# Sample attention on TensorE: score matmuls grouped by sequence and head half, value matmuls widened to both halves

## The chip, the cores and the metric

The kernel runs on one NeuronCore of a Trainium2 chip. The metric is the device time of one launch in microseconds (us), the median over the runs shown. A NeuronCore has TensorE (PE in the profile, with its weight loads listed apart as PEld), VectorE (DVE), ScalarE (ACT), GpSimd (POOL) and SyncE (SP, which here issues the DMAs).

## What is computed

The program is one inference step of a hybrid decoder layer: an input projection, RWKV-7 time mixing and NSA sparse attention side by side, a merge, a PEER expert lookup over 16384 experts, and a gated embedding. It serves 512 prompt tokens and 8 sample sequences of 8 new tokens each. The change touches one stage, the attention of the sample tokens over their cached rows. For one sequence, cut to what matters:

```python
q_pos = PAST_LEN + arange(8)                      # 8 heads in 2 kv groups of 4, HEAD_DIM 64
p_c = masked_softmax(qn . kc)                     # 63 compressed blocks
sel = top_k(importance(p_c), 16)                  # 16 of 17 blocks of 64 keys
p_s = masked_softmax(qr . [past keys of sel, new keys])   # 1024 past keys, 64 new ones
p_w = masked_softmax(qr . [window keys, new keys])        # 512 cached window keys, 64 new ones
o = (p_c . vc) * g0 + (p_s . v) * g1 + (p_w . v_win) * g2
```

## The kernel before

The layer is a series of stages. Each opens a block in which every engine gets its own instruction list, and the next stage begins when all engines have left the block. Inside a block the engines wait for each other on counting semaphores; each engine works its list in the written order.

`sample_attention_stage` handles the eight sequences in four groups of two (`g` = 0 to 3, `NG` = 4). In a group, the 128 partitions hold the query rows: 32 rows (4 heads by 8 tokens) for each of the four pairs of sequence `s` and kv half `kv`, at partition 32 * (2 * s + kv). The contraction of a score is over the 64 partitions `half` of one kv head. A score matmul therefore has 64 by 32 weights (the queries `qs`), and uses one of four positions of TensorE's array: rows 0-63 or 64-127 by `kv`, and a strip of 32 columns by the pair.

TensorE's list is: `scores(0)`, `importance(0)`, and then for each `g`: `scores(g+1)`, `turn_past(g)`, `importance(g+1)`, `turn_rest_and_mix(g)`.

- `scores(g)` waits for the group's cached rows (`landed`) and for the exponentials of the group before (`exps`). It multiplies six sets of keys for each of the four pairs: `cmp` (63 keys), `seln` and `winn` (64 each), `past0`, `past1` and `win` (512 each). That is 24 matmuls, then one for the gates (`grow`, line 1529). The loop over the names is the outer one; the four pairs are the inner ones. VectorE's `choose_blocks` waits for the whole step.
- `importance(g)` is one matmul, `turn_past(g)` twelve transposes of the weighted probabilities, and `turn_rest_and_mix(g)` three more.
- The mix in `turn_rest_and_mix(g)` (line 1564) accumulates values times probabilities over 15 slices of keys: 8 pages, 4 window chunks, new selected, new window, compressed. Each of the 15 slices takes four matmuls, with 64 columns of weights (`v[:, half]`) and 32 moving columns: 60 in a group.

VectorE's list is `choose_blocks(0)`, and for each `g`: `weigh(g)`, `choose_blocks(g+1)`, `take_out(g)`; `take_out` copies the mix result to `k.on`. ScalarE exponentiates the scores (`exp_cmp`, `exp_rest`) and copies transposes from PSUM to `PT`.

The cached rows of a group sit in one of three buffers (`CachedRows.SLOTS` = 3). Groups 0 to 2 are loaded ahead, during the prompt attention. For group 3, SyncE waits for `mixed` of group 0 and then issues the loads:

```python
for g in range(cached.SLOTS, NG):
    sp.wait_ge(e_at, step(PE, "mixed", g - cached.SLOTS))
    cached.load(sp, g)
```

`cached.load` issues two DMAs of window rows and then, in a loop, 16 page DMAs, each with a page number read from a table.

A float32 matmul of this program shows as two matmul instructions, and two weight loads, in the trace; a transpose shows as one. So `scores(g)` is 48 matmul instructions and two of the gates, and a mix is 120.

Of the kernel before, what the change touches and what calls it, by code (L numbers as in the profile page):

```python
# [27 lines left out]
P = 128  # L28
D_MODEL = 1024
KD = D_MODEL // P  # L30
SEQ = 512
DEC_BATCH = 8
DEC_SEQ = 8
TS = DEC_BATCH * DEC_SEQ
T = SEQ + TS
# [3 lines left out]
PAGES = PAST // PAGE  # L39
HD = 64  # L40
# [3 lines left out]
ZK = 18  # L44
# [6 lines left out]
CH = 64  # L51
# [1376 lines left out]
def sample_attention_stage(k, cached):  # L1428
# [8 lines left out]
    nc = k.nc  # L1437
    Z = k.z
    NG = DEC_BATCH // 2
    KEYS = dict(sel=(0, PAST), win=(PAST, WINDOW), seln=(PAST + WINDOW, TS), winn=(PAST + WINDOW + TS, TS),  # L1440
                cmp=(PAST + WINDOW + 2 * TS, CH - 1))
    with ExitStack() as ctx:
        kv_pages, wk, wv, landed = cached.pages, cached.win_k, cached.win_v, cached.landed
# [3 lines left out]
        PT = spare[:, 0:15 * P].rearrange("p (c q) -> p c q", q=P)  # L1447
# [16 lines left out]
        qs = k.sb(ctx, "qs", [P, 2, DEC_BATCH, 4 * DEC_SEQ])  # L1464
# [21 lines left out]
        past = k.ps[:, 0:2, :].rearrange("p b n -> p (b n)")  # L1486
        win, small = k.bank(2), k.bank(3)
        near = spare[:, 15 * P:15 * P + 3 * CH]

        parts = lambda t: (t[:, 0:CH - 1], t[:, CH:2 * CH], t[:, 2 * CH:3 * CH])  # L1490
        cmp, seln, winn = parts(near)
        isum, grow, mix = k.ps[:, 4, 0:CH - 1], k.ps[:, 4, 128:128 + NGATE], k.ps[:, 6, 0:P]
# [3 lines left out]
        @block.sync  # L1496
        def _(sp):
            for dst, name in tables:
                sp.dma_start(dst, k.d[name]).then_inc(loaded, 16)
# [4 lines that stand above are left out]
        @block.tensor  # L1504
        def _(pe):
            pe.wait_ge(loaded, 16 * len(tables))
            pe.wait_ge(packed, 2)
            def scores(g):
                b = g % cached.SLOTS
                pe.wait_ge(landed[b], (g // cached.SLOTS + 1) * 16 * (2 * PAGES + 2))  # L1510
                if g:

                    pe.wait_ge(s_at, step(S, "exps", g - 1))
                pcmp, pseln, pwinn = parts(small)
                for name in ("cmp", "seln", "winn", "past0", "past1", "win"):
                    for s in range(2):
                        seq = 2 * g + s
                        for kv in range(2):
                            half = slice(kv * HD, kv * HD + HD)
                            rows = slice(32 * (2 * s + kv), 32 * (2 * s + kv) + 32)  # L1520
                            page = PAGES * s
                            dst, keys = dict(
                                cmp=(pcmp, k.kc[half, seq, 0:CH - 1]), seln=(pseln, Z[half, ZK + 2, SEQ:T]),
                                winn=(pwinn, Z[half, ZK + 4, SEQ:T]), win=(win, wk[half, b, s, :]),
                                past0=(past[:, 0:512], kv_pages[half, b, page:page + 4, 0:P]),
                                past1=(past[:, 512:], kv_pages[half, b, page + 4:page + 8, 0:P]))[name]
                            nc.tensor.matmul(dst[rows, :], qs[half, int(name == "cmp"), seq, :], keys, start=True, stop=True)

                nc.tensor.matmul(grow, pick[:, g, :], k.gates[0:TS, 4, :], start=True, stop=True).then_inc(e_at, 1)

            def importance(g):
                pe.wait_ge(v_at, step(V, "pc", g))
                nc.tensor.matmul(isum, same[:], pc[:, 0:CH - 1], start=True, stop=True).then_inc(e_at, 1)

            def turn_past(g):
                pe.wait_ge(v_at, step(V, "weighted", g))
                if g:
                    pe.wait_ge(v_at, step(V, "out", g - 1))
                for n in range(12):
                    mm = nc.tensor.transpose(k.ps[:, 5 + n // 4, (n % 4) * P:(n % 4) * P + P], E[:, g % 2, n * P:(n + 1) * P],  # L1540
                                             k.ident[:])
                mm.then_inc(e_at, 1)

            def turn_rest_and_mix(g):
                pe.wait_ge(s_at, step(S, "laid1", g))
                for n, name in enumerate(("seln", "winn", "cmp")):
                    mm = nc.tensor.transpose(k.ps[0:KEYS[name][1], 5, n * P:n * P + P], probs(name, g), k.ident[:])
                mm.then_inc(e_at, 1)
                pe.wait_ge(s_at, step(S, "laid2", g))
                b = g % cached.SLOTS  # L1550
                for n in range(15):
                    for s in range(2):
                        if n < PAGES:
                            rows, v = slice(0, P), kv_pages[:, b, PAGES * s + n, P:2 * P]
                        elif n < PAGES + 4:
                            rows, v = slice(0, P), wv[:, b, s, n - PAGES, :]
                        elif n < PAGES + 6:
                            rows, v = slice(0, TS), (k.vs if n == PAGES + 4 else k.vw)[0:TS, 4, :]
                        else:
                            rows, v = slice(0, CH - 1), k.vc[0:CH - 1, 2 * g + s, :]  # L1560
                        for kv in range(2):
                            half = slice(kv * HD, kv * HD + HD)
                            at = CH * s + 32 * kv
                            mm = nc.tensor.matmul(mix[half, at:at + 32], v[:, half], PT[rows, n, at:at + 32],
                                                  start=n == 0 and s == 0, stop=n == 14 and s == 1)
                mm.then_inc(e_at, 1)

            scores(0)
            importance(0)
            for g in range(NG):  # L1570
                if g + 1 < NG:
                    scores(g + 1)
                turn_past(g)
                if g + 1 < NG:
                    importance(g + 1)
                turn_rest_and_mix(g)
# [1228 lines left out]
```

## Time and profile before

| | |
|---|---|
| time, median of 3 runs | 3261.48 us (3258.84 to 3268.35) |
| time of the profiled execution | 3268.35 us |
| its span in the trace | 3266.5 us |
| mean granted TensorE clock | 0.894 of full speed |
| TensorE busy, matmul / weight load | 2736.7 us / 2293.1 us |
| VectorE / ScalarE / GpSimd busy | 1463.0 us / 1012.3 us / 878.2 us |
| sample attention stage | about 1034.5 to 1134.3 us of the span |

The busy times are sums over a program with many stages, each with another limit, so they don't tell what one stage is worth. PEclk is the TensorE clock that was granted, as a share of 2.4 GHz; 0.50 is 1.2 GHz. Matmul instructions are pipelined: the duration of a single one is longer than the distance from its start to the start of the next, so rates are read from distances or from counts in a stretch.

### The profile page before, as it was taken

To read this page: it belongs to the slowest core of one execution; us is meant where nothing else is said; L and a number is where in the kernel's file an instruction comes from. 1 tells how busy PE (TensorE), PEld (TensorE's weight loads), DVE (VectorE), ACT (ScalarE), POOL (GpSimd) and SP (SyncE) were. 2 spreads that over 40 slices of the span, in tenths; PEclk is the share of its full clock that TensorE was granted. 3 is DMA by queue.
4 is the path that set the end of the run, shared out by engine and by line. 5 is a ranking of instruction groups with operands and counts; after the bars stand their busy time and mean duration, and the time that the engine had idled before them with its cause. 6 is when DMAs were issued, how large, how long until landed. Compare 5 with 4: busy or idle time off the path is not lost. (4 is left out here: it accounts for less than half of the span.)

```text
span 3266.5 us, 52655 instructions
## 1 busy us (share of the span) xinstructions
PE 2736.7 (84%) x20687; PEld 2293.1 (70%) x20687; DVE 1463.0 (45%) x3240; ACT 1012.3 (31%) x1840; POOL 878.2 (27%) x782
## 2 busy tenths in 40 slices
PE   5984877596796599869999978699989999999968
PEld 5983775585564498769999978466666667666647
DVE  3226442202563432347899955233433344344333
ACT  2102110111242202013443366344434444444431
POOL 0000000000000000000011175477656777767600
PEclk8976997698587699989999999799989999999979
DMA  3200000221310222016555535788978988989822
GB/s 104 83 18 6 4 4 34 99 59 59 104 36 5 65 77 77 26 52 208 186 186 185 187 137 197 270 303 313 316 277 286 324 318 320 328 290 325 300 86 69
DMA packets 204509, 516.23 MB, mean 158 GB/s; under 512 B 32002, under 2 KB 99074, under 8 KB 202306
## 3 DMA queue, kind: packets, MB, share of 16 engines
q1 hardware_dynamic: 147970, 345.18, 31.5%
q0 software_dynamic: 56320, 167.98, 14.7%
q8 instruction: 156, 2.56, 0.3%
q14 instruction: 63, 0.52, 0.0%
HBM read 466.27 MB, written 50.92 MB: 158 GB/s over the span
## 5 line engine op out<-in xcount | busy, mean ns | idle before, releaser
L2006 POOL TENSOR_TENSOR wide<-wide,sif 128x2048 f32<-128x2048 f32 (+1 forms) x10 | 52.8, 5279 | 1816.3 <-DVE wide L2122 1816.3
L2257 POOL DMA_INDIRECT dots<-dots,place x320 | 348.2, 1088 | 250.3 <-PE ps L2311 111.3
L1871 PE MATMUL ps<-h_hi,u_hi 128*128 128x320 f32 x1024 | 321.6, 314 | 8.4 <-DVE u_lo L2028 8.2
L2283 PE MATMUL ps<-h_hi,u_hi 128*128 128x256 f32 x1024 | 302.1, 295 | 23.5 <-issue 11.7
L1871 PE MATMUL ps<-h_lo,u_hi 128*128 128x320 f32 x1024 | 317.6, 310 | 0.0
L1871 PE MATMUL ps<-h_hi,u_lo 128*128 128x320 f32 x1024 | 317.4, 310 | 0.0
L2283 PE MATMUL ps<-h_lo,u_hi 128*128 128x256 f32 x1024 | 295.0, 288 | 20.9 <-issue 20.3
L2283 PE MATMUL ps<-h_hi,u_lo 128*128 128x256 f32 x1024 | 295.0, 288 | 16.3 <-issue 16.1
L2261 POOL DMA_INDIRECT v_row<-in_peer_v,expert x240 | 272.9, 1137 | 73.2 <-issue 73.2
L2283 PEld LDWEIGHTS ps<-h_hi,u_hi 128*128 128x128 f32 x1024 | 198.1, 193 | 105.3 <-issue 88.4
L2392 DVE TENSOR_TENSOR v_lo<-v_raw,v_hi 128x1024 fp32r<-128x1024 f32 x128 | 157.1, 1227 | 252.3 <-ACT v_hi L2341 137.6
L2028 DVE TENSOR_TENSOR u_lo<-u_raw,u_hi 128x1024 fp32r<-128x1024 f32 x128 | 180.2, 1408 | 118.6 <-ACT u_hi L1932 117.6
L2295 PE MATMUL ps<-v_hi,w_hi 128*128 128x512 f32 x512 | 217.8, 425 | 12.2 <-issue 11.2
L2283 PEld LDWEIGHTS ps<-h_lo,u_hi 128*128 128x128 f32 x1024 | 199.1, 194 | 27.2 <-issue 21.9
L2283 PEld LDWEIGHTS ps<-h_hi,u_lo 128*128 128x128 f32 x1024 | 199.3, 195 | 23.2 <-issue 22.7
L320 PE MATMUL ps<-h_hi,w_hi 128*128 128x288 f32 x768 | 167.3, 300 | 54.4 <-DVE w_lo L306 54.4
L2295 PE MATMUL ps<-v_hi,w_lo 128*128 128x512 f32 x512 | 206.1, 403 | 7.7 <-issue 7.5
L2295 PE MATMUL ps<-v_lo,w_hi 128*128 128x512 f32 x512 | 208.0, 406 | 3.9 <-issue 3.6
L2387 DVE TENSOR_TENSOR u_lo<-u_raw,u_hi 128x1024 fp32r<-128x1024 f32 x128 | 156.9, 1227 | 113.0 <-ACT u_hi L2334 72.3
L1871 PEld LDWEIGHTS ps<-h_hi,u_hi 128*128 128x128 f32 x1024 | 193.6, 189 | 11.5 <-DVE u_lo L2028 10.9
L1871 PEld LDWEIGHTS ps<-h_lo,u_hi 128*128 128x128 f32 x1024 | 193.5, 189 | 0.0
L1871 PEld LDWEIGHTS ps<-h_hi,u_lo 128*128 128x128 f32 x1024 | 193.3, 189 | 0.0
(457 smaller groups left out, 5643.3 us busy)
## 6 DMA issues: line engine op xcount, KB each, us to landing
u_raw<-in_peer_u SPq DMA_DIRECT2D x256, 512.0 KB
v_raw<-in_peer_v SPq DMA_DIRECT2D x128, 512.0 KB
dots<-dots SPq DMA_DIRECT2D x128, 160.0 KB, 1.8
g<-gate_matrix SPq DMA_DIRECT2D x32, 512.0 KB
wt<-in_w_in SPq DMA_DIRECT2D x24, 512.0 KB, 3.6
pages<-in_cmp_pages SPq DMA_DIRECT2D x64, 128.0 KB, 2.1
kv_pages<-in_sel_pages SPq DMA_DIRECT2D x64, 128.0 KB, 2.1
wt<-in_w_zg SPq DMA_DIRECT2D x16, 512.0 KB, 3.7
```

Source lines behind the costliest of these rows:

```text
L320: mm = nc.tensor.matmul(k.bank(2 * b + h, TH), lhs, r[:, c, h * TH:(h + 1) * TH], start=c == 0 and n == 0, stop=c == KD - 1 and n == 2)
L1871: mm = nc.tensor.matmul(k.bank(j % 2, TX), lhs, r[:, c, TD:T], start=c == 0 and p == 0, stop=c == KD - 1 and p == 2)
L2006: nc.gpsimd.tensor_tensor(hot4, hot4, which, ALU.mult).then_inc(numbered, 1)
L2028: nc.vector.tensor_tensor(u_lo[:, j % RH], u_raw[:, j % RU], u_hi[:, j % RH].bitcast(F32), ALU.subtract).then_inc(parted, 1)
L2257: nc.gpsimd.indirect_dma_start(dots[:, s:s + 1], None, dots_flat, bass.IndirectOffsetOnAxis(f.place[:, s:s + 1], 0)).then_inc(d_got[s % SL ...
L2261: nc.gpsimd.indirect_dma_start(v_row(s), None, v_rows, bass.IndirectOffsetOnAxis(f.expert[:, s:s + 1], 0)).then_inc(v_got[s % SLOTS], 16)
L2283: mm = nc.tensor.matmul(up_bank(j), lhs, r[:, c, 0:TD], start=c == 0 and n == 0, stop=c == KD - 1 and n == 2)
L2295: mm = nc.tensor.matmul(k.bank(g), lhs, r, start=j == 0 and n == 0, stop=j == NT - 1 and n == 2)
L2387: nc.vector.tensor_tensor(u_lo[:, j % 2], u_raw[:, j % RU], u_hi[:, j % 2].bitcast(F32), ALU.subtract).then_inc(u_parted, 1)
L2392: nc.vector.tensor_tensor(v_lo[:, j % 2], v_raw[:, j % RV], v_hi[:, j % 2].bitcast(F32), ALU.subtract).then_inc(v_parted, 1)
```

## The change

In `scores` the loops are turned round: the pairs of sequence and kv half become the outer loops, and all six sets of keys of a pair are multiplied one after another. The 24 matmuls, their shapes and their outputs are the same. In the mix, a matmul no longer takes one kv half (64 weight columns) with its 32 moving columns; it takes both halves (128 weight columns) with the 64 moving columns of a sequence. The products of one half's values with the other half's probabilities land in parts of `mix` that nobody reads. The sequences become the outer loop, and a group has 30 matmuls.

```diff
-                pcmp, pseln, pwinn = parts(small)
-                for name in ("cmp", "seln", "winn", "past0", "past1", "win"):
-                    for s in range(2):
-                        seq = 2 * g + s
-                        for kv in range(2):
-                            half = slice(kv * HD, kv * HD + HD)
-                            rows = slice(32 * (2 * s + kv), 32 * (2 * s + kv) + 32)
-                            page = PAGES * s
-                            dst, keys = dict(
-                                cmp=(pcmp, k.kc[half, seq, 0:CH - 1]), seln=(pseln, Z[half, ZK + 2, SEQ:T]),
-                                winn=(pwinn, Z[half, ZK + 4, SEQ:T]), win=(win, wk[half, b, s, :]),
-                                past0=(past[:, 0:512], kv_pages[half, b, page:page + 4, 0:P]),
-                                past1=(past[:, 512:], kv_pages[half, b, page + 4:page + 8, 0:P]))[name]
-                            nc.tensor.matmul(dst[rows, :], qs[half, int(name == "cmp"), seq, :], keys, start=True, stop=True)
+                for s in range(2):
+                    seq = 2 * g + s
+                    for kv in range(2):
+                        half = slice(kv * HD, kv * HD + HD)
+                        rows = slice(32 * (2 * s + kv), 32 * (2 * s + kv) + 32)
+                        qr, qn = qs[half, 0, seq, :], qs[half, 1, seq, :]
+                        for n in range(2):
+                            nc.tensor.matmul(past[rows, n * 512:(n + 1) * 512], qr,
+                                             kv_pages[half, b, PAGES * s + 4 * n:PAGES * s + 4 * n + 4, 0:P],
+                                             start=True, stop=True)
+                        nc.tensor.matmul(win[rows, :], qr, wk[half, b, s, :], start=True, stop=True)
+                        pcmp, pseln, pwinn = parts(small)
+                        nc.tensor.matmul(pcmp[rows, :], qn, k.kc[half, seq, 0:CH - 1], start=True, stop=True)
+                        nc.tensor.matmul(pseln[rows, :], qr, Z[half, ZK + 2, SEQ:T], start=True, stop=True)
+                        nc.tensor.matmul(pwinn[rows, :], qr, Z[half, ZK + 4, SEQ:T], start=True, stop=True)
...
-                for n in range(15):
-                    for s in range(2):
-                        if n < PAGES:
-                            rows, v = slice(0, P), kv_pages[:, b, PAGES * s + n, P:2 * P]
...
-                        for kv in range(2):
-                            half = slice(kv * HD, kv * HD + HD)
-                            at = CH * s + 32 * kv
-                            mm = nc.tensor.matmul(mix[half, at:at + 32], v[:, half], PT[rows, n, at:at + 32],
-                                                  start=n == 0 and s == 0, stop=n == 14 and s == 1)
+                for s in range(2):
+                    seq = 2 * g + s
+                    cols = slice(CH * s, CH * s + CH)
+                    terms = [(kv_pages[:, b, PAGES * s + n, P:2 * P], PT[:, n, cols]) for n in range(PAGES)]
+                    terms += [(wv[:, b, s, n, :], PT[:, PAGES + n, cols]) for n in range(4)]
+                    terms += [(k.vs[0:TS, 4, :], PT[0:TS, 12, cols]), (k.vw[0:TS, 4, :], PT[0:TS, 13, cols]),
+                              (k.vc[0:CH - 1, seq, :], PT[0:CH - 1, 14, cols])]
+                    for n, (lhs, rhs) in enumerate(terms):
+                        mm = nc.tensor.matmul(mix[:, cols], lhs, rhs, start=n == 0, stop=n == len(terms) - 1)
```

## Rows read from the trace of the kernel before

**Rows 1.** The page: span, and busy time of TensorE.

```profile
span 3266.5 us, 52655 instructions
PE 2736.7 (84%) x20687; PEld 2293.1 (70%) x20687; DVE 1463.0 (45%) x3240; ACT 1012.3 (31%) x1840; POOL 878.2 (27%) x782
```

**Rows 2.** Busy time and clock by stretch: the stage, and the first mix.

```profile
core 0: us, PE busy (x) PEld busy (x) DVE busy (x) ACT busy (x) POOL busy (x), PEclk, DMA share, GB/s
...
1067.20:1073.70 6.50, 6.49 (x120) 6.43 (x120) 3.62 (x9) 2.53 (x8) 0.00 (x0) 0.51 0.01 3
...
1034.50:1134.30 99.80, 59.55 (x748) 42.35 (x748) 42.14 (x181) 19.50 (x52) 0.00 (x0) 0.63 0.12 36
```

**Rows 3.** What TensorE waited for in the stage: total, times, longest.

```profile
PE ps L1527 <- DMA kv_pages<-in_sel_pages: 8.8, 1, 8.8
PE ps L1527 <- ACT probs L1592: 7.6, 1, 7.6
```

**Rows 4.** Timeline, second scores to second mix: start, duration, instructions [idle before].

```profile
1056.28 0.43 PE L1527 MATMUL ps<-kc,qs 64*32 64x63 f32 x8 [7.57 <-ACT probs L1592]
...
1061.35 0.40 PE L1529 MATMUL ps<-gates,pick 64*128 64x24 f32 x2
...
1067.21 3.61 PE L1564 MATMUL ps<-z,kv_pages 128*64 128x32 f32 x64 [0.63 <-ACT z L1606]
...
1073.49 0.19 ACT L1592 ACTIVATION_READ_ACCUMULATOR probs<-z,nm 128x1 f32 x1
...
1073.88 0.43 PE L1527 MATMUL ps<-kc,qs 64*32 64x63 f32 x8
...
1075.77 22.61 SPq L1424 DMA_DIRECT2D kv_pages<-in_sel_pages  x16
...
1078.68 0.40 PE L1529 MATMUL ps<-gates,pick 64*128 64x24 f32 x2
...
1084.54 3.63 PE L1564 MATMUL ps<-z,kv_pages 128*64 128x32 f32 x64 [0.63 <-ACT z L1606]
```

**Rows 5.** Timeline, the last scores and the wait ahead of them.

```profile
1100.11 0.43 PE L1527 MATMUL ps<-kc,qs 64*32 64x63 f32 x8 [8.80 <-DMA kv_pages<-in_sel_pages]
...
1105.45 0.40 PE L1529 MATMUL ps<-gates,pick 64*128 64x24 f32 x2
```

**Rows 6.** Timeline, first scores: weight loads ahead of 512-column matmuls.

```profile
1040.84 0.19 PEld L1527 LDWEIGHTS ps<-kv_pages,qs 64*32 64x32 f32 x4 [0.66 <-issue]
1041.69 0.19 PEld L1527 LDWEIGHTS ps<-kv_pages,qs 64*32 64x32 f32 x4 [0.66 <-issue]
```

**Rows 7.** Timeline, prompt attention: 512-column matmuls in one position.

```profile
955.21 1.12 PE L1299 MATMUL ps<-z,qr 64*128 64x512 f32 x2
956.17 1.02 PE L1300 MATMUL ps<-z,qr 64*128 64x512 f32 x2
957.12 0.98 PE L1310 MATMUL ps<-ident,probs 128*128 128x128 f32 x7
```

**Rows 8.** By stretch: lines 332, 1120 and 1299 (columns as in rows 2).

```profile
201.60:203.60 2.00, 1.94 (x18) 1.97 (x18) 0.00 (x0) 1.22 (x1) 0.00 (x0) 1.00 0.00 0
...
619.00:646.10 27.10, 27.07 (x127) 27.07 (x128) 0.90 (x9) 3.01 (x7) 0.00 (x0) 0.50 0.31 96
...
955.20:957.10 1.90, 1.90 (x5) 0.67 (x4) 0.29 (x1) 0.43 (x3) 0.00 (x0) 1.00 0.00 0
```

**Rows 9.** Groups by line and shape: count | busy, mean ns | idle before.

```profile
L1564 PE MATMUL ps<-z,kv_pages 128*64 128x32 f32 x256 | 14.3, 292 | 2.5 <-ACT z L1606 2.5
...
L1120 PE MATMUL ps<-xp,w 128*128 128x66 f32 x128 | 27.6, 421 | 24.0 <-DMA w<-in_cmp_w 24.0
...
L332 PE MATMUL ps<-wg,h_lo 128*128 128x24 f32 x64 | 18.3, 372 | 0.0
```

**Rows 10.** By stretch: clock in the second and last scores (columns as in rows 2).

```profile
1059.30:1060.30 1.00, 1.00 (x9) 0.22 (x5) 0.00 (x0) 0.00 (x0) 0.00 (x0) 0.50 0.00 0
1060.30:1061.30 1.00, 1.00 (x12) 0.20 (x4) 0.00 (x0) 0.00 (x0) 0.00 (x0) 0.93 0.00 0
...
1103.50:1104.50 1.00, 1.00 (x12) 0.19 (x4) 0.00 (x0) 0.00 (x0) 0.00 (x0) 0.50 0.00 0
1104.50:1105.50 1.00, 1.00 (x9) 0.06 (x1) 0.00 (x0) 0.00 (x0) 0.00 (x0) 0.84 0.00 0
```

More of the change, by code:

```diff
@@ L1550, in turn_rest_and_mix @@
                 b = g % cached.SLOTS
-                for n in range(15):
-                    for s in range(2):
-                        if n < PAGES:
-                            rows, v = slice(0, P), kv_pages[:, b, PAGES * s + n, P:2 * P]
[L1555 to L1560, printed above, removed]
-                        for kv in range(2):
-                            half = slice(kv * HD, kv * HD + HD)
-                            at = CH * s + 32 * kv
-                            mm = nc.tensor.matmul(mix[half, at:at + 32], v[:, half], PT[rows, n, at:at + 32],
-                                                  start=n == 0 and s == 0, stop=n == 14 and s == 1)
+                for s in range(2):
[7 more added lines that the diff above has]
+                        mm = nc.tensor.matmul(mix[:, cols], lhs, rhs, start=n == 0, stop=n == len(terms) - 1)
                 mm.then_inc(e_at, 1)
```

## Prediction

> **What bounds the kernel now.** I read the page first: TensorE is the busiest engine, in a program of many stages [rows 1]. That average says nothing about the stage of the change, so I took the table of stretches next. The stage lasts 99.8 us, with TensorE busy 59.55 us at a mean clock of 0.63 [rows 2]. No other stage runs beside it, so what its chain of work gains or loses, the kernel does. The waits then tell where TensorE stands still: once 8.8 us for the page loads of group 3, once 7.6 us for the first exponentials [rows 3]. The timeline tells what ends last in each group. From the end of the second scores (1061.35) two chains run: VectorE and ScalarE choose blocks and exponentiate until 1073.68, and TensorE turns, waits for ScalarE's copies and mixes until about 1073.9. The third scores start at 1073.88, when both are done [rows 4]. The two chains end together, so the mix has no slack: any microsecond it loses is lost to the stage. The scores have none either, as `choose_blocks` waits for all of them. The one slack is behind the first mix: SyncE then issues 16 page loads in 22.6 us, and the fourth scores start at 1100.11, 26.2 us after the mix ended [rows 4, 5].
>
> **The change, part 1: the order of the scores.** A score matmul uses one of four positions of the array. Today the inner loops walk through the four positions. The weight loads of two such rounds of four instructions start 0.85 us apart, at the low clock [rows 6]. In the prompt attention, four 512-column instructions that follow each other in one position take 1.91 us at full clock, 0.48 us each [rows 7, 8]; at the low clock such an instruction would be twice that, 0.96 us at most. So a round of four costs what one instruction costs alone: four positions work at the same time. After the change six matmuls (12 instructions) of one position follow each other, and only at the three seams can one position's last small matmul overlap the next one's first.
> Sum of one `scores`, at 1.2 GHz: today 24 instructions of 512 columns make 6 rounds of 0.85, 5.1 us, and 24 of 63 or 64 columns, an eighth as long, 0.64 us: 5.8 us. One position at a time it is four times that, 23.1 us, or 11.5 us at 2.4 GHz. The clock stands at 0.50 when scores start. It rises about 4.2 us after the first matmul of the second scores and about 4.7 us after that of the last [rows 4, 5, 10]. I take 4.2 us at the low clock and (23.1 - 4.2) / 2 = 9.4 us after it: 13.6 us. Today the second scores take 5.07 us [rows 4]. So each `scores` costs 8.5 us more. Bounds: 11.5 us (full clock from the start, +6.4) and 23.1 us (low clock throughout, +18.0); if weight loads in one position don't hide, the 0.48 of rows 7 in place of 0.43 adds 1.2 us. Nothing covers it: while it runs, VectorE has only `weigh` (3.3 us) to do.
>
> **Part 2: the mix.** Today 120 instructions with 64 weight columns take 6.5 us at a clock of 0.51, 54 ns each [rows 2, 9]. After it there are 60, with 128 weight columns and 64 moving ones. The price of those is in the trace twice. Line 1120, 128 by 128 weights and 66 moving columns, is nearly the same form: 128 instructions in 27.1 us, 212 ns each, at 0.50 [rows 8, 9]. Line 332 has the same weights and only 24 moving columns, and at full clock still takes 2.00 / 18 = 111 ns [rows 8, 9]. So the moving columns are hidden and the weight load sets the pace, in proportion to the clock: 212 ns at 1.2 GHz, 111 at 2.4. Which clock? Line 1120 stayed at 0.50 for 27.1 us of unbroken work, and the mix of today falls to 0.51 and stays there [rows 2, 8]. I take 1.2 GHz: 60 x 0.212 = 12.7 us, +6.2. The lower bound is 60 x 0.111 = 6.7 us, +0.2. Half the instructions, each four times as long: the 64-column loads of the two kv halves lie in two halves of the array and overlap today, the 128-column load fills it.
> The Trainium skill ("TensorE: Matmul & The Clock Gate", section on LDWEIGHTS) puts a load at its columns divided by 1.2, in ns: 107 ns for 128 columns, whatever the contraction. By it a mix would be 60 x 107 = 6.4 us, no dearer than now, and the kernel would lose 25 us instead of 50. The 212 ns at the low clock speak against it; the 111 ns at full clock fit.
>
> **The sum over the stage.** First scores +8.5; second +8.5; first mix +6.2. Then the stretch to the fourth scores: third scores 13.6, the 5.9 us between scores and mix (1078.68 to 1084.54 [rows 4]), second mix 12.7, together 32.2 against the 26.2 of the loads: +6.0, and TensorE takes the place of the DMA as what ends last. Of the 8.5 + 6.2 lost there, 8.7 are hidden. Fourth scores +8.5, third mix +6.2 (`take_out` of it stands ahead of `weigh(3)` in VectorE's list, and the last transposes wait for that), fourth mix +6.2. In all 8.5 x 3 + 6.2 x 3 + 6.0 = 50.1 us. SyncE's loads are issued later by the first mix's end and otherwise unmoved; no transfer, no VectorE or ScalarE instruction is added or removed.
> Against the profiled execution that is 3268.35 + 50.1 = 3318.5. That run was the slowest of three, 6.9 us above their median, so I forecast 3261.5 + 50.1 = 3311.6 us, and 3304 to 3320 if this case holds.
>
> **The rivals.**
> - *The clock doesn't rise in the scores.* No row has a stream in one 64 by 32 position, so its clock is open, and line 1120 shows 27 us of unbroken work that brought no rise [rows 8]. Against it: the prompt attention's 512-column stream in one position was at 1.00 [rows 8], though with 128 weight columns. Price: +18.0 for three scores, stretch 23.1 + 5.9 + 12.7 = 41.7 against 26.2, so 54 + 15.5 + 18.6 = +88 us: 3349.
> - *The mix is no dearer* (load at 107 to 111 ns). Then three scores +25.5, and the stretch 13.6 + 5.9 + 6.7 = 26.2 just fits the loads: +25.5, 3287. It needs the high clock in a stream that never had it [rows 2, 8].
> - *The order doesn't matter*, since TensorE starts a later position's matmul past one that waits for its own. Then only the mix costs, and the stretch has 5.1 + 5.9 + 12.7 = 23.7, within 26.2: three mixes, +18.6, 3280. No row here has a queue in which this would show. The Trainium skill (same page, "Packing small matmuls") lets only weight loads be pulled ahead and has matmuls start and end in program order.
> - *Not slower: an instruction costs its issue, not its columns.* Both today's mix (54 ns) and a score round would then be bound by a price per instruction, the scores would stay at 5.1 us and a mix of 60 would take 3.3 us. Three mixes then end ahead of the exponentials, which still end at 12.3 us after the scores, and only the last gains, 3.2 us: 3258, within what can be told. It decides wherever a 128-column load costs under about 108 ns at the low clock; 212 ns in line 1120 speak against it [rows 8].
>
> **How the numbers follow.** Forecast 0.62; clock stays low 0.16; mix no dearer 0.09; order without effect 0.05; price by instruction 0.07; 0.01 for a gain I don't see. A measurement of this kernel can tell about 0.3%, 9.8 us, from no change. Slower by more than that: 0.62 + 0.16 + 0.09 + 0.05 = 0.92. Same 0.07, faster 0.01. The range 3282 to 3352 holds the forecast, the low clock and the dear scores with the cheap mix, 0.87 together.
>
> **What would show it.** In the profile after: each `scores` (first matmul to `grow`) about 13.6 us, its 512-column matmuls starting 0.85 us apart for about 4 us and 0.43 us apart after that; PEclk 0.50, then 1.00. The mix 60 instructions, 0.21 us apart, 12.7 us, clock 0.50. No wait of TensorE for `kv_pages` ahead of the fourth scores. The stage about 150 us long. I am wrong if the 512-column matmuls of one pair start closer than 0.4 us, if PEclk stays at 0.50 to the end of the scores, or if mix matmuls are nearer 0.11 us.

## The result, and the profile after

The change makes the kernel slower: 3346.95 us median of 4 runs (3336.59 to 3353.82), against 3260.16 us before (3253.86 to 3268.35). The ratio is 1.026, with a 95% interval of 1.0231 to 1.0287. The profiled execution took 3353.14 us, with a span of 3351.3. The forecast was 3312 us in a range of 3282 to 3352. The time lies inside the range, but near its upper end: what happened is the rival "the clock doesn't rise in the scores" (3349 us, chance 0.16), not the case that was taken as the likeliest.

The waits of TensorE in the stage after the change (total us, times, longest) answer to [rows 3]:

```profile
PE ps L1534 <- DVE pc L1634: 11.1, 4, 3.3
PE ps L1521 <- ACT probs L1587: 7.6, 1, 7.6
```

The wait for `kv_pages`, 8.8 us before, is gone. That is no gain: TensorE now comes to the fourth scores after the pages have landed. The table of stretches has the three kinds of stretch that the forecast priced. The columns are those of [rows 2]: stretch, its length, busy time and instructions of each engine, PEclk, DMA share, GB/s.

```profile
1076.30:1098.20 21.90, 21.86 (x48) 6.01 (x48) 2.30 (x10) 0.00 (x0) 0.00 (x0) 0.50 0.00 0
1106.10:1119.70 13.60, 13.55 (x60) 13.09 (x60) 3.39 (x8) 2.53 (x9) 0.00 (x0) 0.50 0.01 1
1119.70:1141.60 21.90, 21.90 (x49) 6.03 (x48) 2.95 (x14) 0.00 (x0) 0.00 (x0) 0.50 0.40 126
...
1037.50:1229.30 191.80, 160.46 (x508) 91.34 (x508) 42.10 (x181) 19.49 (x52) 0.00 (x0) 0.51 0.06 19
```

The first row is the second scores: 21.9 us, where it was 5.07 [rows 4], and PEclk is 0.50 all through, where it rose after some 4 us [rows 10]. The second row is the first mix: 60 instructions in 13.6 us, where 120 took 6.5 [rows 2]. The last row is the whole stage: 191.8 us against 99.8, so +92.0, and a mean clock of 0.51 against 0.63.

The timeline of TensorE shows what one position at a time looks like (start, duration, instructions). These are the third scores, right behind the end of the first mix, which answer to the line at 1073.88 in [rows 4]:

```profile
1119.71 3.62 PE L1521 MATMUL ps<-kv_pages,qs 64*32 64x512 f32 x4
1123.13 1.91 PE L1524 MATMUL ps<-win_k,qs 64*32 64x512 f32 x2
1124.83 0.41 PE L1526 MATMUL ps<-kc,qs 64*32 64x63 f32 x2
...
1141.62 0.62 PE L1530 MATMUL ps<-gates,pick 64*128 64x24 f32 x2
```

Four instructions of one position take 1123.13 - 1119.71 = 3.42 us, 0.855 each. Before, four of four positions took that time together [rows 6].

At the seam from the first pair to the second, in the first scores, the start times are worth a close look:

```profile
1047.43 0.41 PE L1526 MATMUL ps<-kc,qs 64*32 64x63 f32 x2
1047.64 0.31 PE L1527 MATMUL ps<-z,qs 64*32 64x64 f32 x1
1047.64 1.06 PE L1521 MATMUL ps<-kv_pages,qs 64*32 64x512 f32 x1
1047.74 0.31 PE L1527 MATMUL ps<-z,qs 64*32 64x64 f32 x1
1047.85 0.41 PE L1528 MATMUL ps<-z,qs 64*32 64x64 f32 x2
```

The `kv_pages` matmul at 1047.64 belongs to the second pair and stands last in the program. It starts ahead of three small ones of the first pair (one at 1047.74, two from 1047.85). So TensorE does start a matmul of another position past ones that wait. How far it does so became a question for the experiments.

The other stages vary by more than a fine reading would allow. From the first to the last start of the expert stage's 256-column matmuls (line 2283 before) it was 1055.8 us in the profile of before and 1043.5 us in that of after, and between 1019.5 and 1052.4 us in the profiles of the experiments, none of which touches that stage. That can account for the gap between the stage's +92.0 us and the medians' +86.8 us; a ratio of 1 + 92.0 / 3260 = 1.0282 lies inside the interval. It is also why I read the experiments from the stage first. "The stage" below means the time from the first score matmul to the start of the last mix matmuls (those of `vc`) of group 3: 93.7 us before (1039.34 to 1133.04), 185.8 us after.

### The profile page after: what moved, and what is told of

The parts are those of the page before. It is cut to its first block and busy times, and to the rows that moved or that the text cites. A ratio compares the mean times of both kernels' runs of the same rounds, so it can differ in the third digit from the quotient of the medians.

```text
span 3351.3 us, 52175 instructions
## 1 busy us (share of the span) xinstructions
PE 2831.1 (84%) x20447; PEld 2347.7 (70%) x20447; DVE 1461.5 (44%) x3240; ACT 1011.9 (30%) x1840; POOL 877.3 (26%) x782
```

## The experiments

The edits of the scores are inside `scores(g)`, those of the mix inside `turn_rest_and_mix(g)`; what a section doesn't edit is as before. Each ratio compares an experiment with the kernel before as timed alongside it, and that kernel's median differed from one set of runs to the next: 3243.67 us for the experiments on each half of the change and on two positions at a time, 3264.78 us for the wide weights, the 128 moving columns and the page numbers read ahead, 3242.37 us for all rows and for the last kernel, and 3244.15 us in a single run for how far TensorE runs ahead. So absolute times may be compared only within such a set. A kernel with a single run has no interval, and is read from its trace alone.

**Each half of the change alone.** First the new order of the scores with the old mix:

```diff
-                for name in ("cmp", "seln", "winn", "past0", "past1", "win"):
-                    for s in range(2):
...
+                for s in range(2):
+                    for kv in range(2):
...
```

> Only the order of the scores is changed, the mix is that of before. Theory A (the order costs, as positions no longer work together and the clock stays at 1.2 GHz): each scores step 21.9 us instead of 5.1, +16.8 for three of them; from the first mix's end to the fourth scores 21.9 + 7.4 + 6.7 = 36.0 us instead of 26.2, +9.8; transposes after the scores at the low clock +2 twice. In all about +64 us, ratio 1.020. Theory B (the two edits need each other, and the clock stays low in the scores because the mix ahead of them never warms it): scores at 0.50 then 1.00, 13 us each, +8 three times, the stretch within 26.2: about +25 us, ratio 1.008.

Measured: 3309.84 us median, ratio 1.0212 (1.0165 to 1.0259). The stage took 158.4 us, +64.7. In the table of stretches, the first scores, the first mix and the third scores:

```profile
1039.10:1061.00 21.90, 21.85 (x48) 6.01 (x48) 0.00 (x0) 0.00 (x0) 0.00 (x0) 0.50 0.00 1
...
1103.00:1109.70 6.70, 6.68 (x120) 6.56 (x120) 3.37 (x8) 2.53 (x8) 0.00 (x0) 0.50 0.01 2
1109.70:1131.60 21.90, 21.90 (x50) 6.03 (x48) 2.95 (x14) 0.00 (x0) 0.00 (x0) 0.50 0.38 126
```

Theory A holds: about +64 us was expected. The low clock has nothing to do with the mix ahead of the scores: the first scores, with no mix ahead, stand at 0.50 too.

Then the new mix with the old scores:

```diff
-                for n in range(15):
-                    for s in range(2):
...
+                for s in range(2):
+                    for n, (lhs, rhs) in enumerate(terms):
+                        mm = nc.tensor.matmul(mix[:, cols], lhs, rhs, start=n == 0, stop=n == len(terms) - 1)
```

> Only the mix is changed to 30 matmuls with 128 weight columns, the scores are those of before. Theory A (a 128-column load costs 212 ns at the low clock and sets the pace): each mix 13.6 us instead of 6.7, +6.9 for the first, third and fourth; the second is covered by the page loads (5.1 + 5.9 + 13.6 = 24.6 us, within 26.2). In all about +21 us, ratio 1.0065, and the wait for kv_pages about 2 us instead of 8.8. Theory B (the low clock in the mix comes from the long cold scores ahead of it; with short scores it starts at 1.00 and stays there): mixes of 6.7 us, no difference.

Measured: 3259.38 us median, ratio 1.0054 (1.0026 to 1.0082); the stage 114.3 us, +20.6. The four mixes stood at the low clock, behind short scores as well (the first two, then the fourth; PEclk was 0.51 in the third), and the wait for the pages shrank but stayed:

```profile
1067.00:1080.50 13.50, 13.48 (x60) 13.06 (x60) 3.62 (x9) 2.53 (x8) 0.00 (x0) 0.50 0.01 1
1091.20:1104.70 13.50, 13.49 (x60) 13.09 (x60) 3.62 (x9) 2.53 (x8) 0.00 (x0) 0.50 0.32 93
...
1140.40:1153.90 13.50, 13.50 (x60) 13.07 (x60) 0.00 (x0) 0.00 (x0) 0.00 (x0) 0.50 0.00 0
```

```profile
PE ps L1527 <- DMA kv_pages<-in_sel_pages: 1.9, 1, 1.9
```

Theory A again. The two halves add to 64.7 + 20.6 = 85.3 us of the 92.1 of both. The missing 6.8 fit the second mix, which costs 6.9 us more: the page loads still cover it when the mix alone is dearer, and no longer when the scores ahead of it are.

**Two positions at a time.** The loops over the kv halves, and then over the sequences, are put inside the names again:

```diff
-                for name in ("cmp", "seln", "winn", "past0", "past1", "win"):
-                    for s in range(2):
+                for s in range(2):
+                    for name in ("cmp", "seln", "winn", "past0", "past1", "win"):
                         seq = 2 * g + s
                         for kv in range(2):
```

> Scores with the sequences outside, the names next and the two kv halves inside: two positions, in different rows of the array, alternate. Mix of before. Theory A (time is columns divided by the positions in use, clock open): 11.5 us per scores at the low clock, +6.4 three times, the stretch 11.5 + 5.9 + 6.7 within 26.2: about +19 us, ratio 1.006; if the clock rises after some 4 us as before, 8 us per scores and +9 us, ratio 1.003. Theory B (only different column strips work together): 21.9 us per scores, +64 us as with one position.

Measured: 3253.63 us, ratio 1.0035 (1.0006 to 1.0065); the stage 97.1 us, +3.4. The four scores took 6.2, 5.8, 6.6 and 6.8 us, less than the 8 expected. The clock is not the reason; for the first scores it rose 4.05 us after their start:

```profile
1043.60:1046.00 2.40, 2.33 (x16) 1.00 (x18) 0.00 (x0) 0.00 (x0) 0.00 (x0) 0.50 0.00 0
1046.00:1048.00 2.00, 2.00 (x24) 1.30 (x24) 0.00 (x0) 0.00 (x0) 0.00 (x0) 0.57 0.00 0
1048.00:1049.80 1.80, 1.80 (x14) 0.33 (x6) 0.00 (x0) 0.00 (x0) 0.00 (x0) 1.00 0.00 0
```

The reason is in the timeline. The second sequence's first matmuls (`kc`) start while six 512-column ones of the first sequence, three in each position, have yet to start:

```profile
1043.67 0.42 PE L1527 MATMUL ps<-kc,qs 64*32 64x63 f32 x4 [4.95 <-DMA iota<-in_iota]
...
1044.31 2.77 PE L1527 MATMUL ps<-kv_pages,qs 64*32 64x512 f32 x6
1046.03 0.42 PE L1527 MATMUL ps<-kc,qs 64*32 64x63 f32 x4
```

The other pairing keeps both positions in the same 64 rows:

```diff
-                for name in ("cmp", "seln", "winn", "past0", "past1", "win"):
-                    for s in range(2):
-                        seq = 2 * g + s
-                        for kv in range(2):
+                for kv in range(2):
+                    for name in ("cmp", "seln", "winn", "past0", "past1", "win"):
+                        for s in range(2):
+                            seq = 2 * g + s
```

> Scores with the kv halves outside, the names next and the two sequences inside: two positions in the same 64 rows of the array and different column strips alternate. Mix of before. Theory A (any two positions work together): as with two halves, 11.5 us at the low clock or 8 with a rise, +19 or +9 us. Theory B (matmuls that read the same 64 rows wait for each other): 21.9 us per scores, +64 us.

Measured: 3254.69 us, ratio 1.0022 (0.9994 to 1.005), which can't be told from no change; the stage 100.4 us, +6.7, with scores of 7.9, 6.5, 7.2 and 7.8 us. Theory A: positions in the same rows work together as well. In both experiments the clock did rise, though here it took about 7.4 us from the first matmul of the first scores (PEclk 0.57 from 1045.0 to 1048.4, after 0.50). Neither tells what two positions in one half of the rows do to the clock for long: here too the matmuls of the other half join in early, from 1042.88, 2.4 us after the first.

**How far TensorE runs ahead.** If up to three instructions of a position can wait while those of a later position start, the cost of an order depends on how many of one position stand in a row. Two kernels were made for this, with the mix of before: passes over the four pairs with two names each, and with three.

```diff
-                for name in ("cmp", "seln", "winn", "past0", "past1", "win"):
-                    for s in range(2):
+                for names in (("past0", "past1"), ("win", "cmp"), ("seln", "winn")):
+                    for s, kv, name in [(s, kv, name) for s in range(2) for kv in range(2) for name in names]:
```

> Scores in three passes over the four pairs, each with two names per pair (past0 past1, then win cmp, then seln winn), mix of before. A 512-column instruction takes one slot, 0.855 us at the low clock. Theory A (TensorE starts a later position's matmul past up to three matmuls that wait for an earlier position, as the start times after the change and of the two halves show): the four instructions of a pair's first pass are one running and three waiting, so all four pairs start at once, 6 slots in all, scores of 5 to 5.8 us, the 512-column matmuls of four pairs starting within 0.1 us of each other though they don't stand next to each other in the program. Theory B (matmuls start strictly in program order): each pair starts 3 slots after the one before it, about 19 slots, 16 us at the low clock, 10 or more if it rises.

Measured: 3263.11 us in a single run; the stage 93.8 us, as before. The first scores took 5.03 us (1037.85 to 1042.88):

```profile
1037.85 3.66 PE L1527 MATMUL ps<-kv_pages,qs 64*32 64x512 f32 x16 [5.03 <-DMA iota<-in_iota]
1041.26 1.32 PE L1527 MATMUL ps<-win_k,qs 64*32 64x512 f32 x8
...
1042.88 0.40 PE L1529 MATMUL ps<-gates,pick 64*128 64x24 f32 x2
```

The 16 instructions of `kv_pages` take 3.4 us, four slots of 0.855, though four of each position stand in a row. Theory A to the slot. With three names in a pass:

```diff
+                for names in (("past0", "past1", "win"), ("cmp", "seln", "winn")):
```

> Scores in two passes over the four pairs, each with three names per pair (past0 past1 win, then the three small ones), mix of before. Theory A (up to three matmuls of a position wait while a later position's are started): a pair's six instructions of 512 columns let the next pair start two slots after it, so 3 x 2 + 6 = 12 slots, 10.9 us with the small ones at the low clock, 7.6 us if the clock rises after 4.2 us. The second pair's first matmul starts 1.7 us after the first pair's. Theory B (strict program order): five slots between pairs, 21 slots, 20 us at the low clock, 12 if it rises; the second pair starts 4.3 us after the first.

Measured: 3247.07 us in a single run; the stage 100.1 us. The first scores took 7.63 us (1038.03 to 1045.66), where theory A had 7.6 and theory B 12. The weight loads show the second position coming in at the third slot, 1.71 us after the first, when three loads stand at one time:

```profile
1038.03 0.18 PEld L1527 LDWEIGHTS ps<-kv_pages,qs 64*32 64x32 f32 x2 [5.13 <-DMA iota<-in_iota]
1038.89 0.17 PEld L1527 LDWEIGHTS ps<-kv_pages,qs 64*32 64x32 f32 x1 [0.68 <-issue]
1039.74 0.18 PEld L1527 LDWEIGHTS ps<-kv_pages,qs 64*32 64x32 f32 x3 [0.68 <-issue]
```

So in this kernel the order cost nothing with four instructions (two float32 matmuls) of one position in a row, and did with six; the changed one has twelve.

**Why the clock stays low.** The forecast rested on a 512-column stream in one 64 by 128 position that stood at 1.00 [rows 7, 8]. So I widened the weights of the changed scores to that form:

```diff
-                        qr, qn = qs[half, 0, seq, :], qs[half, 1, seq, :]
+                        half, quad = slice(0, HD), slice(4 * (g // 2), 4 * (g // 2) + 4)
+                        qr, qn = (qs[half, m, quad, :].rearrange("p s q -> p (s q)") for m in range(2))
```

> The changed order of the scores, mix of before, but every score matmul takes 128 columns of queries (four sequences) from the first 64 rows, in one 64 by 128 position, and writes all 128 rows of its output; the scores are so not those of the reference. Moving columns and number of matmuls are the same as after the change. Theory A (the clock stayed at 0.50 after the change because only a 64 by 32 position was at work): the clock rises about 4 us after the first matmul, and a scores step takes about 13.6 us, with 512-column matmuls 0.43 us apart after the rise. Theory B (it stays low since one matmul follows another in one position, whatever its width): 0.50 throughout and 23 us per scores.

Measured: 3334.71 us in a single run; the stage 171.9 us. The first two scores of 25.6 us:

```profile
1048.10:1073.80 25.70, 25.65 (x48) 13.17 (x49) 0.00 (x0) 0.00 (x0) 0.00 (x0) 0.50 0.00 1
1085.90:1111.50 25.60, 25.60 (x48) 13.11 (x49) 2.25 (x10) 0.00 (x0) 0.00 (x0) 0.50 0.00 0
```

Theory A fell, and it was mine. Four times as many weight columns don't raise the clock; they only add time. The stream of [rows 7] was a bad witness: its four instructions lasted 1.91 us, among matmuls most of which have 128 rows of weights, while the same form alone stood at 0.50 for 25.6 us here. So others had most likely brought the clock at which it ran.

What was left was the other side of the weights. The next kernel has the same matmuls in the same order, 32 weight columns each, but contracts over all 128 partitions (both kv halves in one sum):

```diff
-                        qr, qn = qs[half, 0, seq, :], qs[half, 1, seq, :]
+                        qr, qn = qs[:, 0, seq, :], qs[:, 1, seq, :]
...
-                        nc.tensor.matmul(win[rows, :], qr, wk[half, b, s, :], start=True, stop=True)
+                        nc.tensor.matmul(win[rows, :], qr, wk[:, b, s, :], start=True, stop=True)
```

> The changed order of the scores with the mix of before, but every score matmul contracts over all 128 rows (both kv halves) instead of 64, with 32 weight columns, one position at a time; the scores are so not those of the reference. Matmuls, moving columns and weight columns are those of scores-only. Theory A (the clock stays at 0.50 in these scores as only half of the array's rows work, and the weight columns don't count, as the wide weights showed): the clock rises some 4 us after the first matmul and a scores step takes about 13 us, the first matmul of the 512-column ones 0.85 us apart and then 0.43. Theory B (it stays low whenever one position at a time works in float32): 0.50 throughout, 21.9 us as in scores-only.

Measured: 3260.52 us in a single run; the stage 117.4 us. The first scores before and after the rise, and the second scores whole:

```profile
1038.30:1042.00 3.70, 3.65 (x5) 0.89 (x6) 0.00 (x0) 0.00 (x0) 0.00 (x0) 0.50 0.00 0
1043.00:1051.40 8.40, 8.40 (x43) 2.88 (x41) 0.00 (x0) 0.00 (x0) 0.00 (x0) 1.00 0.01 2
1063.10:1075.80 12.70, 12.65 (x48) 3.91 (x48) 2.30 (x10) 0.00 (x0) 0.00 (x0) 0.88 0.00 0
```

The timeline has the two rates in it, 4 instructions in 3.42 us and then 2 in 0.86:

```profile
1038.35 3.62 PE L1521 MATMUL ps<-kv_pages,qs 128*32 128x512 f32 x4 [5.03 <-DMA iota<-in_iota]
...
1041.77 1.30 PE L1524 MATMUL ps<-win_k,qs 128*32 128x512 f32 x2
...
1044.76 1.02 PE L1524 MATMUL ps<-win_k,qs 128*32 128x512 f32 x2
1045.62 0.27 PE L1526 MATMUL ps<-kc,qs 128*32 128x63 f32 x2
```

With all 128 rows at work the clock rises about 4 us after the first matmul, and the scores take 13.1 us (1038.35 to 1051.48) instead of 21.9. The forecast had 13.6 for such a rise. The rows contracted are the only difference to the scores-only kernel, so in this order of the scores they are what makes 0.50 or 1.00 of its clock. They aren't the whole of it: the matmuls of the mix over pages contract over 128 rows too, and with 64 moving columns stood at 0.50. As to the scores, then, it was the clock that the forecast had wrong, and not the arithmetic around it.

**The mix with more moving columns.** The changed mix, each matmul with the probabilities of both sequences:

```diff
-                    terms = [(kv_pages[:, b, PAGES * s + n, P:2 * P], PT[:, n, cols]) for n in range(PAGES)]
+                    terms = [(kv_pages[:, b, PAGES * s + n, P:2 * P], PT[:, n, :]) for n in range(PAGES)]
...
-                        mm = nc.tensor.matmul(mix[:, cols], lhs, rhs, start=n == 0, stop=n == len(terms) - 1)
+                        mm = nc.tensor.matmul(mix, lhs, rhs, start=n == 0, stop=n == len(terms) - 1)
```

> The changed mix with 128 moving columns instead of 64 (both sequences' probabilities each time, so that the mix is not that of the reference), scores of before. Theory A (the load of 128 weight columns sets the pace): a mix takes no longer than with 64 moving columns, 13.6 us at the low clock, and less if the clock rises in it. Theory B (moving columns set the pace as soon as one position is in use): about 0.21 us more or twice the time, up to 25 us.

Measured: 3279.51 us in a single run; the stage 101.6 us, against 114.3 with 64 moving columns. The first mix fell from 13.5 to 9.1 us (1071.91 to 1081.02), though it streams twice the columns:

```profile
1071.90:1076.00 4.10, 4.09 (x22) 4.09 (x23) 3.62 (x9) 0.14 (x1) 0.00 (x0) 0.58 0.00 0
1076.00:1081.00 5.00, 5.00 (x41) 4.53 (x39) 0.00 (x0) 2.38 (x8) 0.00 (x0) 1.00 0.01 3
```

Theory A: the load sets the pace, and the further columns brought the clock. In the second mix the clock rose later, and it took about 10.2 us (1090.06 to 1100.2).

**A version that beats both kernels.** The only slack of the stage was the wait for the pages of group 3. Here SyncE reads the 16 page numbers ahead of its wait for the first mix, and `load` issues one DMA for each in a written-out loop:

```diff
             for g in range(cached.SLOTS, NG):
+                pages = [sp.value_load(k.table[0:1, g * 2 * PAGES + i:g * 2 * PAGES + i + 1], min_val=0,
+                                       max_val=k.n_phys - 1) for i in range(2 * PAGES)]
                 sp.wait_ge(e_at, step(PE, "mixed", g - cached.SLOTS))
-                cached.load(sp, g)
+                cached.load(sp, g, pages)
```

> The kernel of before, but SyncE reads the 16 page numbers of group 3 ahead of its wait for the first mix, so that the page loads follow each other without a read between them. If the 22.6 us of issuing are the reads of page numbers (1.4 us per page), the loads are issued in about 7 us, the rows land before the second mix ends, the wait of 8.8 us ahead of the fourth scores goes, and the kernel gains about 8.6 us, ratio 0.9974. If the transfers themselves are the limit, or the issue takes 1.4 us without the read too, nothing changes.

Measured: 3244.21 us median against 3264.78, ratio 0.9933 (0.9903 to 0.9963). SyncE's timeline, which answers to the line at 1075.77 in [rows 4], has the 16 loads in 9.19 us instead of 22.61, where about 7 were expected:

```profile
1078.07 9.19 SPq L1424 DMA_DIRECT2D kv_pages<-in_sel_pages  x16
```

TensorE no longer waits for `kv_pages`; the end of the first mix and the fourth scores lie 17.4 us apart (1076.94 to 1094.30) instead of 26.2. The stage took 83.1 us, -10.6: 8.8 from the wait, the rest mainly from a clock that was higher in the fourth scores (4.66 us instead of 5.34) and around the last mix. So the transfers weren't the limit; the issuing loop was. The edit takes away two things at once, the reads and the loop around them, and which of the two cost more isn't shown. The 10.6 us alone would be a ratio of 0.9967, just outside the interval; where the rest of the measured gain comes from is open, though the other stages vary by more than that from profile to profile.

Last, that kernel with 64 moving columns in the old mix, which keeps its 64 weight columns and its two positions:

```diff
-                            at = CH * s + 32 * kv
-                            mm = nc.tensor.matmul(mix[half, at:at + 32], v[:, half], PT[rows, n, at:at + 32],
+                            mm = nc.tensor.matmul(mix[half, CH * s:CH * s + CH], v[:, half], PT[rows, n, CH * s:CH * s + CH],
                                                   start=n == 0 and s == 0, stop=n == 14 and s == 1)
```

> Page numbers read ahead, as before, and the mix of before (60 matmuls with 64 weight columns) with 64 moving columns instead of 32, the further products landing in parts nobody reads. Theory A (the load of 64 weight columns sets the pace, 54 ns a matmul instruction with two positions, and the clock may rise as it did with 128 moving columns): a mix of at most 6.7 us, 5.3 if the clock rises 4 us into it; three of the four mixes end together with the exponentials, so at most 1.5 us beside reading ahead, ratio to before 0.993 to 0.997, not to be told from reading ahead alone. Theory B (moving columns set the pace): 13 us a mix, +7 us for each of four, ratio about 1.005.

Measured: 3237.11 us median against 3242.37, ratio 0.997 (0.9943 to 0.9997); the stage 77.9 us, -15.8. Twice the columns in less time, as the clock rose in all four mixes (the first, third and fourth here; the second took some 5.9 us at 0.62):

```profile
1070.90:1076.20 5.30, 5.30 (x120) 5.18 (x120) 3.60 (x9) 1.39 (x4) 0.00 (x0) 0.68 0.01 3
...
1102.20:1107.30 5.10, 5.10 (x120) 4.92 (x120) 3.59 (x9) 1.20 (x3) 0.00 (x0) 0.72 0.01 3
1116.50:1121.30 4.80, 4.80 (x120) 4.63 (x120) 0.00 (x0) 0.00 (x0) 0.00 (x0) 0.77 0.02 3
```

A high clock alone isn't the sign of more columns: with three names in a pass and 32 moving columns the first mix took 5.7 us at 0.61. But there the clock was still high from the scores and fell within the mix (the 32 instructions of `win_v` took 1.84 us); here it starts low and rises (they took 1.04 us). The stage of this kernel is the shortest of all, 5.2 us shorter than with reading ahead alone. More than the 1.5 us expected came of it, since the higher clock carried over into the scores behind each mix (the third took 3.04 us, 1077.49 to 1080.53). Which of the two kernels is the faster isn't settled: the stage favours this one, the ratios favour reading ahead alone, and their intervals overlap. Both beat the kernel before, by well under 1%, this one by an interval that barely excludes no change.

## Why the prediction was right or wrong

- **What bounds the stage** was right. The two chains that end together left the mix no slack: the mix alone cost the stage 20.6 us, three times 6.9. The slack ahead of the fourth scores was used up and TensorE took the place of the DMA, as forecast.
- **Four positions work together, and one at a time costs four times the columns**: right. The low-clock sum was 23.1 us; 21.9 were measured. The three seams save about 0.4 us each: three small instructions of the pair before are overtaken.
- **The clock in the scores**: wrong, and this is the step that failed. "I take 4.2 us at the low clock and (23.1 - 4.2) / 2 = 9.4 us after it" assumed a rise that didn't come. It made each scores step 13.6 us instead of 21.9, and is most of the way from the forecast's 50 us to the stage's 92. With all 128 rows contracting, the same stream rose and took 13.1 us, so the arithmetic around the clock was sound. The bound of 23.1 us and the rival that carried it (+88 us) kept the result in the range; the likeliest case missed it by 35 us. That the rival's 3349 us is about 2 us from the measured 3346.95 is in part luck: three scores came out some 4 us cheaper than it had them, while the transposes, the mixes and the stretch to the fourth scores cost some 7 us more, and the medians rose by 5 us less than the stage. Its chance of 0.16 was too low: there was no row of such a stream, and the one stretch used as a witness was too short, and too close to other work, to be one.
- **The mix**: right in its mechanism, mis-sized by 0.9 us. 60 x 0.212 = 12.7 us was forecast and 13.5 to 13.6 measured, 0.226 us per instruction: the page slices ran at 0.217 (16 in 3.47 us), the joins between slices of different tensors took more. The clock stayed at 1.2 GHz, as forecast from line 1120. The Trainium skill's figure for a 128-column load ("TensorE: Matmul & The Clock Gate", LDWEIGHTS), 107 ns, does not fit the float32 mix here at the low clock, whose instructions start 217 ns apart; the measurement decides.
- **A term that was left out**: the transposes after the scores. They ran at full clock before, as the scores had just raised it; after the change they started at 0.50. From the end of the scores to the mix it was 7.9, 7.4 and 7.9 us instead of 5.9.
- **The rivals** that the order doesn't matter, and that an instruction costs its issue, did not come about: the scores alone cost the stage 64.7 us, and 60 mix instructions took twice the time of 120. But the first one's mechanism, that TensorE starts a later position's matmul past one that waits, exists; it reaches past three instructions and no further, so the changed order, with twelve in a row, outran it. The forecast drew on the Trainium skill ("TensorE: Matmul & The Clock Gate", "Packing small matmuls") against it, that matmuls start in program order. Between positions they don't: in the trace after a matmul starts ahead of three that come before it in the program, and two names in a pass cost nothing.

## What to carry to other kernels

Small float32 matmuls that use different positions of the array should be mixed in program order: with six of a position in a row the same 24 matmuls took 21.9 us instead of 5.1 (all of it at 1.2 GHz), with three 7.6, and with two still 5.0. Fewer, wider matmuls were no gain where the weight load set the pace: 60 with 128 weight columns took twice the time of 120 with 64. And take the clock of a new stream only from a long stretch of the same form with its own rise in it; where there is none, price both levels and give them like chances.

## What was not expected of the hardware

- TensorE starts instructions of another position past up to three that wait for theirs: the second position came in after 1.71 us with six 512-column instructions in a row, and at once with four.
- 21.9 us of unbroken 512-column float32 matmuls in 64 by 32 positions, and 25.6 us in a 64 by 128 position, stayed at 1.2 GHz; in a 128 by 32 position the clock rose after some 4 us. The Trainium skill ("TensorE: Matmul & The Clock Gate", Part 1) has sustained activity release the throttle; unbroken work alone didn't do it here. Why the rows made the difference and the weight columns didn't stays open, and so does why the changed mix, with 128 rows over its pages, stayed at 1.2 GHz until it had more moving columns.
- More moving columns made the first mix shorter: 13.5 us with 64 and 9.1 with 128 behind 128-column loads; 6.7 us with 32 and 5.3 with 64 behind 64-column loads. In both the load hides the further columns, and the clock rose.
- A loop that reads each page number ahead of its load cost 0.8 us more for each load than 16 loads written out with the numbers read before: 22.6 us against 9.2.
